# Identity products between two layers, token numbers in two parts, and a re-dealt order of the attention's compressed branch and value products

### What does this kernel compute?

```python
for layer in range(2):
    x = LN(DN_ALPHA * x + mixers[layer](x))
    x = LN(DN_ALPHA * x + hier_moe(x))

# layer 1's mixer (sparse attention), for each token and head
o_c = softmax(q @ kcmp)         @ vcmp     # compressed blocks, 15 of them
o_s = softmax(q @ k_sel, causal) @ v_sel   # at 256 tokens: all blocks are selected
o_w = softmax(q @ k_win, causal) @ v_win
out = (g0 * o_c + g1 * o_s + g2 * o_w) @ w_out

# hier_moe: top group, then the two best of its 8 experts, 32 experts in all
y[token] += w * (silu(x @ w_gate[e]) * (x @ w_up[e])) @ w_down[e]
```

### What was edited?

- Between the layers, 13 identity products are put ahead of layer 1's first transposes, and three more behind each of the two transposes, into bank 1.
- The sorted token numbers for the indirect loads are made, copied and signalled in two parts: gathers 0 and 1 wait for the first part; the second part is computed in the middle of the first expert's gate/up product.
- `blocks_sum` of the attention's compressed branch is cut into four parts, done by VectorE in units 2 to 5 rather than all in unit 3. TensorE's transposes of its result and ScalarE's evacuation go from unit 5 to unit 8.
- `values(0)` to `values(7)` come one for each unit from 9 to 16 (before: two in unit 6, one in 7, then one in every even unit); 8 to 10 stay in units 18, 20 and 22. VectorE's evacuations of finished outputs move from units 7 and 9 to 11 and 13.

```diff
@@ -197,6 +197,8 @@
 
         SC = [0, 1, 2, 6]
         OB = [5, 7, 5, 7]
+        VALUES_AT = {9: (0,), 10: (1,), 11: (2,), 12: (3,), 13: (4,), 14: (5,), 15: (6,), 16: (7,), 18: (8,), 20: (9,), 22: (10,)}
+        EVAC_AT = {11: 0, 13: 1, 17: 2}
         BLOCK_OF = [0, 0, 1, 1] + [2] * 4 + [3] * 4
 
         def pt_at(n):
@@ -413,8 +415,8 @@
                 pool.memset(xsT[:, :, NSLOT:NPAD], 0.0).then_inc(S["pads_zeroed"], 1)
                 for t in range(NT):
                     pool.wait_ge(S[f"x_stored{t}"], 16 * (L + 1))
-                pool.wait_ge(S["toks_ready"], L + 1)
                 for i in range(4):
+                    pool.wait_ge(S["toks_ready"], 2 * L + i // 2 + 1)
                     pool.indirect_dma_start(xg[i], None, x_rows[L], bass.IndirectOffsetOnAxis(ap=toks[:, i:i + 1], axis=0)).then_inc(S[f"rows_in{i}"], 16)
                 pool.wait_ge(S["offs_ready"], L + 1)
 
@@ -547,8 +549,10 @@
                         last = tr(bank[b][:, 128 * j:128 * j + 128], qz[:, t, x, j].rearrange("p u d -> p (u d)"), ident)
                     last.then_inc(S["qT_ps"], 1)
 
+                keep_clock(13)
                 for t in range(NT):
                     transpose_x(t, 3 + t)
+                    keep_clock(3, 1)
                     pe.wait_ge(S["xT_evac"], 6 + 2 * t)
                     project_in(0, t)
                 project_in(1, 0)
@@ -689,20 +693,15 @@
                     turn(n)
                     if n == 1:
                         scores_c(1)
-                    if n == 5:
+                    if n == 8:
                         pe.wait_ge(S["pc_ready"], 1)
                         for t in range(NT):
                             for x in range(2):
                                 last = tr(bank[7][:, 256 * t + 128 * x:256 * t + 128 * x + 128],
                                           pc[:, t, 8 * x:8 * x + 8].rearrange("p h c -> p (h c)"), ident)
                         last.then_inc(S["pcT_ps"], 1)
-                    if n == 6:
-                        values(0)
-                        values(1)
-                    if n == 7:
-                        values(2)
-                    if n >= 8 and n % 2 == 0:
-                        values(n // 2 - 1)
+                    for p in VALUES_AT.get(n, ()):
+                        values(p)
                     if n >= UNITS - 4:
                         pe.wait_ge(S["o_evac"], 3)
                         m = n - (UNITS - 4)
@@ -745,12 +744,15 @@
                     if c % 4 == 3:
                         last.then_inc(S["first_ps"], 1)
 
-                pe.wait_ge(S["pick_ready"], 2 * L + 2)
-                for i in range(4):
+                def tokens(i):
                     for t in range(NT):
                         last = mm(bank[1][:, 128 + i:129 + i], pick[:, t, 128 * i:128 * i + 128], tok[:, t:t + 1],
                                   start=(t == 0), stop=(t == NT - 1))
-                last.then_inc(S["toks_ps"], 1)
+                    if i % 2:
+                        last.then_inc(S["toks_ps"], 1)
+                pe.wait_ge(S["pick_ready"], 2 * L + 2)
+                tokens(0)
+                tokens(1)
 
                 def turn_rows(i):
                     pe.wait_ge(S[f"rows_in{i}"], 16 * (L + 1))
@@ -763,8 +765,10 @@
                         last.then_inc(S["gather_ps"], 1)
 
 
-                def gate_up(wg, wu, s, window=xw):
+                def gate_up(wg, wu, s, window=xw, between=None):
                     for k in range(KT):
+                        if k == 4 and between:
+                            between()
                         mm(bank[4][0:64, :], window[:, k, :], wg[:, k, :], start=(k == 0), stop=(k == KT - 1))
                         last = mm(bank[4][64:128, :], window[:, k, :], wu[:, k, :], start=(k == 0), stop=(k == KT - 1))
                     last.then_inc(s, 1)
@@ -816,9 +820,13 @@
                     scatter(S["sc_out"], end, first=first)
 
 
+                def late_tokens():
+                    pe.wait_ge(S["toks_ready"], 2 * L + 1)
+                    tokens(2)
+                    tokens(3)
                 pe.wait_ge(S["first_act"], L + 1)
                 pe.wait_ge(S["first_dve"], L + 1)
-                gate_up(arrive(EXP_BASE[L], 0, KT), arrive(EXP_BASE[L] + 1, 0, KT), S["gu_done"], xsT[:, :, 0:WIN])
+                gate_up(arrive(EXP_BASE[L], 0, KT), arrive(EXP_BASE[L] + 1, 0, KT), S["gu_done"], xsT[:, :, 0:WIN], late_tokens)
                 turn_rows(0)
                 turn_rows(1)
                 turn_rows(2)
@@ -1401,21 +1409,25 @@
                         v.tensor_tensor(vbd[:, x], bank[5][:, 64 + 64 * x:128 + 64 * x].unsqueeze(1).to_broadcast([128, 8, 64]),
                                         own.unsqueeze(2).to_broadcast([128, 8, 64]), ALU.mult).then_inc(S["vbd_ready"], 1)
 
-                def blocks_sum():
-
-                    dve.wait_ge(S["pc_exp"], 1)
-                    step(v.tensor_tensor(pc, pc, cmp_mul.unsqueeze(2).to_broadcast([128, NT, NH, NB]), ALU.mult))
-                    settle()
-                    step(v.tensor_reduce(cmx, pc, axis=AX.X, op=ALU.add))
-                    settle()
-                    step(v.tensor_scalar(cmx, cmx, TINY, None, ALU.max))
-                    settle()
-                    step(v.reciprocal(cmx, cmx))
-                    settle()
-                    dve.wait_ge(S["gl_evac"], 4)
-                    step(v.tensor_tensor(cmx, cmx, gates[:, :, :, 0], ALU.mult))
-                    settle()
-                    v.tensor_tensor(pc, pc, cmx.unsqueeze(3).to_broadcast([128, NT, NH, NB]), ALU.mult).then_inc(S["pc_ready"], 1)
+                def blocks_sum(part):
+
+                    if part == 0:
+                        dve.wait_ge(S["pc_exp"], 1)
+                        step(v.tensor_tensor(pc, pc, cmp_mul.unsqueeze(2).to_broadcast([128, NT, NH, NB]), ALU.mult))
+                    elif part == 1:
+                        settle()
+                        step(v.tensor_reduce(cmx, pc, axis=AX.X, op=ALU.add))
+                        settle()
+                        step(v.tensor_scalar(cmx, cmx, TINY, None, ALU.max))
+                    elif part == 2:
+                        settle()
+                        step(v.reciprocal(cmx, cmx))
+                        settle()
+                        dve.wait_ge(S["gl_evac"], 4)
+                        step(v.tensor_tensor(cmx, cmx, gates[:, :, :, 0], ALU.mult))
+                    else:
+                        settle()
+                        v.tensor_tensor(pc, pc, cmx.unsqueeze(3).to_broadcast([128, NT, NH, NB]), ALU.mult).then_inc(S["pc_ready"], 1)
 
                 def evac_o(B):
                     dve.wait_ge(S["pv_done"], B + 1)
@@ -1431,10 +1443,10 @@
                         own_rows()
                     if n == 1:
                         blocks_max()
-                    if n == 3:
-                        blocks_sum()
-                    if n in (7, 9, 17):
-                        evac_o((7, 9, 17).index(n))
+                    if 2 <= n <= 5:
+                        blocks_sum(n - 2)
+                    if n in EVAC_AT:
+                        evac_o(EVAC_AT[n])
                 evac_o(3)
 
             def moe(L):
@@ -1550,12 +1562,14 @@
                 step(v.tensor_reduce(rt[:, 736:737], cnt, axis=AX.X, op=ALU.max))
                 dve.wait_ge(S["first_ps"], 2 * L + 2)
                 v.tensor_copy(xsT[:, 4:8, 0:WIN], bank[3][:, 0:4 * WIN].rearrange("p (c s) -> p c s", c=4)).then_inc(S["first_dve"], 1)
-                dve.wait_ge(S["toks_ps"], L + 1)
-                v.tensor_copy(toks[:, :], bank[1][:, 128:132]).then_inc(S["toks_ready"], 1)
+                dve.wait_ge(S["toks_ps"], 2 * L + 1)
+                v.tensor_copy(toks[:, 0:2], bank[1][:, 128:130]).then_inc(S["toks_ready"], 1)
                 settle()
                 step(v.tensor_copy(offi[0:1, :], offw[0:1].rearrange("p w e -> p (w e)")))
                 settle()
                 v.tensor_copy(mxi[0:1, 0:1], rt[0:1, 736:737]).then_inc(S["offs_ready"], 1)
+                dve.wait_ge(S["toks_ps"], 2 * L + 2)
+                v.tensor_copy(toks[:, 2:4], bank[1][:, 130:132]).then_inc(S["toks_ready"], 1)
                 def times_up(h, s):
                     v.tensor_tensor(h, h, bank[5][:, :].rearrange("p (k u s) -> p k u s", k=4, u=2)[:, :, 1, :], ALU.mult).then_inc(s, 1)
 
```

### Where does the old version spend its time?

How to read it: one execution, slowest core, us unless ns; L and a number is a source line. 1 busy time by engine, 2 the same in 40 slices (tenths; PEclk the granted TensorE clock), 3 DMA queues, 4 the chain that set the end, 5 groups by cost and what they waited for, 6 DMA issues and landing times.

```text
span 1255.1 us, 14676 instructions
## 1 busy us (share of the span) xinstructions
PE 1185.5 (94%) x5574; PEld 524.1 (42%) x5574; DVE 275.7 (22%) x814; ACT 206.3 (16%) x482; POOL 83.6 (7%) x125
## 2 busy tenths in 40 slices
PE   8999999999997999987999899989999997999985
PEld 7866533333332333333446656533333332333332
DVE  3425311111111111113133635211111110111113
ACT  1401111011010100111123642110110110101101
POOL 0000100000000000000100430100000000000000
PEclk9999999999998999999999899999999998999998
DMA  9974699999999999999983026699999999999993
GB/s 352 408 321 168 255 390 422 428 429 428 428 428 427 428 428 427 431 427 398 297 271 135 1 90 252 264 415 430 429 428 429 428 429 425 428 429 428 428 429 137
DMA packets 51373, 452.54 MB, mean 361 GB/s; under 512 B 4240, under 2 KB 8400, under 8 KB 26752
## 3 DMA queue, kind: packets, MB, share of 16 engines
q1 hardware_dynamic: 47904, 440.55, 85.5%
q0 software_dynamic: 2704, 9.23, 2.2%
q10 hardware_dynamic: 720, 2.12, 0.4%
HBM read 448.74 MB, written 3.15 MB: 360 GB/s over the span
## 4 chain that ended last, share of the span: by engine, by line
PE 77%; DMA 13%; ACT 4%; DVE 4%; issue 2%; POOL 0%; SPq 0%; DVEq 0%; POOLq 0%; ACTq 0%
PE bank L768 30%; PE bank L779 14%; DMA ring<-in_l_expert_w_up 11%; PE bank L788 8%; PE bank L529 6%; PE bank L474 4%; PE bank L501 4%; ACT work L1105 2%; PE bank L492 1%; PE bank L841 1%; PE bank L655 1%; DMA work<-x_rows,ints 1%; PE bank L627 1%; PE bank L769 1%; PE bank L743 1%
## 5 line engine op out<-in xcount | busy, mean ns | idle before, releaser
L768 PE MATMUL bank<-ring,work 128*64 128x512 f32 x1024 | 456.6, 599 | 24.9 <-issue 12.8
L769 PE MATMUL bank<-ring,work 128*64 128x512 f32 x1024 | 456.8, 600 | 0.0
L768 PEld LDWEIGHTS bank<-ring,work 128*64 128x64 f32 x1024 | 136.3, 138 | 330.1 <-issue 327.8
L779 PE MATMUL bank<-ring,work 128*64 128x512 f32 x512 | 232.2, 596 | 5.9 <-DVE work L1560 5.9
L780 PE MATMUL bank<-ring,work 128*64 128x512 f32 x512 | 232.2, 597 | 0.0
L1560 DVE TENSOR_TENSOR work<-work,bank 128x256 f32<-128x256 f32 x64 | 26.9, 421 | 626.3 <-ACT work L1097 626.3
L788 PE MATMUL bank<-work 64*128 64x512 f32 x512 | 127.2, 615 | 9.9 <-DVE work L1588 2.1
L769 PEld LDWEIGHTS bank<-ring,work 128*64 128x64 f32 x1024 | 136.5, 138 | 0.0
L1101 ACT ACTIVATE work<-bank 128x512 f32<-128x512 f32 x62 | 37.0, 597 | 591.4 <-PE bank L769 591.4
L779 PEld LDWEIGHTS bank<-ring,work 128*64 128x64 f32 x512 | 70.0, 138 | 150.3 <-issue 143.5
L423 POOL COPY work<-work 128x512 f32 x62 | 38.1, 615 | 803.8 <-PE bank L769 759.8
(11 more groups left out here) (239 smaller groups left out, 738.1 us busy)
## 6 DMA issues: line engine op xcount, KB each, us to landing
ring<-in_l_expert_w_gate SPq DMA_DIRECT2D x64, 2048.0 KB, 21.6
ring<-in_l_expert_w_up SPq DMA_DIRECT2D x64, 2048.0 KB, 25.8
ring<-in_l_expert_w_down SPq DMA_DIRECT2D x64, 2048.0 KB, 28.0
ring<-in_l_w_in SPq DMA_DIRECT2D x9, 2048.0 KB, 19.7
ring<-in_l_w_out SPq DMA_DIRECT2D x2, 2048.0 KB, 20.8
ring<-in_l_w_out SPq DMA_DIRECT2D x8, 512.0 KB, 16.6
ring<-in_l_w_in SPq DMA_DIRECT2D x4, 512.0 KB, 7.6
work<-in_l_ln_g POOLq DMA_DIRECT2D x4, 512.0 KB, 10.7
```

What stands on the lines that cost most here:

```text
L768: mm(bank[4][0:64, :], window[:, k, :], wg[:, k, :], start=(k == 0), stop=(k == KT - 1))
L769: last = mm(bank[4][64:128, :], window[:, k, :], wu[:, k, :], start=(k == 0), stop=(k == KT - 1))
L779: mm(bank[6][0:64, :], hin[:, k, :], wd[:, k, 0:512], start=(k == 0), stop=(k == 3))
```

### How fast was the old version?

| | before |
|---|---|
| median of 3 runs | 1254.32 us (1253.79 to 1255.63) |
| the profiled execution | 1257.12 us |
| its span in the profile | 1255.1 us, mean granted clock 0.982 |
| TensorE busy | 1185.5 us, 94% |
| VectorE / ScalarE / GpSimd busy | 22% / 16% / 7% |
| HBM read | 448.74 MB, 360 GB/s over the span |
| chain that ended last | TensorE 77%, DMA 13%, ScalarE 4%, VectorE 4% |

### Faster or slower?

The kernel needs nearly the same time, 0.32% less.

The changed kernel took 1251.86 us at the median of 20 runs (1245.84 to 1258.84), the kernel before 1255.21 us in the 20 runs beside them (1253.24 to 1258.09). The ratio is 0.9968, 95% interval 0.9956 to 0.998: faster by 0.3%, 2.5 to 5.5 us. The medians differ by 3.4 us; the ratio stands for 4.0. The changed kernel scatters over 13 us where the kernel before scatters over 5.

A forecast was written before the change was run, and what follows sets the result against it. TensorE work in the second layer's mixer was taken as the bound, the weight stream restarting after the first gate/up product. Gains of 3.0, 2.4 and 0 sum to 5.4 us off 1254.3, less 0.5: 1249.4 us, range 1246.0 to 1252.6.

The forecast's parts named there:

- an allowance of 0.5: Whole kernel: 0.5 us taken off the summed gain of 5.4 us for the seams.
- the mechanism between the layers: Before layer 1's transposes: 13 identity products fill the 3.42 us layernorm wait and keep the clock; gain about 3.0 us.
- terms of 3.0, 2.4 and 0: Predicted gains in us: products between the layers 3.0, attention's new order 2.4, token-number split 0.
- The attention: Second layer's attention: unit 8 turned at about 705.5 instead of 712.6, end at 745.2 instead of 747.6; gain about 2.4 us.
- The split of the token numbers: First gate/up product: 0.9 us moves from ahead of it into its middle, its end stays; gain 0.
- One for one to the end: Second layer: the weight stream waits for the first gate/up product, so mixer savings reach the end nearly one for one.
- a later stage did not hide the gain: Strongest opposing case: half clock in the attention costs 5 us, DMA-bound stage hides the boundary's gain: 1256 us; slower 0.06.

### Why was the prediction right, and where its terms were off?

The forecast was 1249.4 us, range 1246.0 to 1252.6, faster with chance 0.77, from 1254.3 us before. The change gave 1251.86 us against 1255.21, a gain of 3.4 us by medians and 4.0 by the ratio, where 5.4 us less an allowance of 0.5 were summed. The direction and the mechanism between the layers were right. But with the parts put in one after the other (products between the layers, attention, split) the steps were 1.8, 0.4 and 1.9 us, for terms of 3.0, 2.4 and 0: the total is nearer than its terms, and that is luck.

**The main cause of the gain is TensorE's clock between the layers.** The step said that 13 identity products fill the 3.42 us wait for the layernorm and that the kept clock is worth 3.0 us. The mechanism held: the idle time is 0.33 us, the granted clock of the next 7 us 1.00 instead of 0.51, and the kernel before with these products alone took 1253.44 us against 1255.6 us, ratio 0.9986 (0.9974 to 0.9998), 1.8 us. Two more pairs of kernels that differ in these products alone, with other parts of the change or further identity products in both, gave 1.6 and 1.9 us. The size was off, as it came from one trace. There the stretch from the last expert's output to the first compressed scores has 100.90 us; in the four other profiles without the products it has 99.67 to 99.73 us, and 98.20 us in all six with them. The drop usually costs 1.5 us and in the trace at hand it cost 2.7: there the first transposes were slow too (1.97 us, against 1.32 in the four others and in the changed kernel). On the two levels of the clock, 1.2 and 2.4 GHz, the trace agrees with the Trainium skill, page "TensorE: Matmul & The Clock Gate", section "What's actually happening", which has no levels between them: one instruction of the gate product (512 columns) takes 0.59 us at one level and 1.06 us at the other, and the 0.79 and 0.91 us of the same timeline stand where the clock changed.

**The attention.** The step said that VectorE, not TensorE, sets the pace up to unit 8, that cutting its block sums into parts does not shorten them, that unit 8 would be turned at 705.5 us (18.2 us after the first compressed scores) and that 2.4 us come off. In the profiles this held: over the first 26 us VectorE was no less busy than before (18.9 and 17.4 us), unit 8 came after 18.6 us instead of 25.3, and the stretch is 2.1 us shorter (74.13 to 72.04 us). At the end of the kernel it did not show where it was measured without the split: the new order alone took 1254.74 us, ratio 0.9992 (0.9978 to 1.0007), and the new order together with the products between the layers 1253.3 us, ratio 0.9983, against 0.9986 with those products alone, a step of 0.4 us with overlapping intervals. Only on top of products, split and eight more identity products was it worth 5.1 us. The sum added the parts as if they were independent, and these steps speak against it; why is open. One link shows in the profiles: without the products between the layers TensorE's clock fell 3 us into the attention in four of five, and the new order there took 75.01 us; with them it fell later in all six, and the attention took 72.04 to 72.40 us with the new order (three profiles) and 73.14 to 75.09 us with the old (three).

**The split of the token numbers** was put at 0, as 0.9 us of products only move from ahead of the first gate/up product into its middle. With the split alone the kernel took 1255.86 us, ratio 0.9999, so the sum's term stands there. The reason given left out the clock. Where the eight one-column products (sixteen instructions) stand together, the clock fell behind them in five of six profiles and the stretch to the end of the gate/up product took 38.35 to 40.06 us; in two parts it fell in none of five, and the stretch took 36.97 us. The trace before happened to be the one of six without the drop (36.72 us), so it could not show it. Putting the token numbers back into one part of the changed kernel gave 1253.3 us, ratio 0.9983 (0.9973 to 0.9992): in that company the split is worth about 1.9 us, with overlapping intervals. In a third pair, with the old attention, it was worth nothing (ratios 0.9979 and 0.9983). TensorE waited up to 3.08 us for the last gathered rows in kernels with the split, but the kernel before waited 0.96 us for rows in layer 0 as well, so no price of the split can be read from these waits.

**One for one to the end.** The lead at the restart of the weight stream was 7.7 us and that of the span 7.8 us. In this pair the step held, and a later stage did not hide the gain. It is no rule: from the restart to the end eleven profiles took 454.8 to 459.1 us, as much scatter as the gain itself. The gather's wait fits the Trainium skill, page "DMA: Bandwidth & Descriptors", section "Issuing engines are not separate DMA queues", by which loads of all issuing engines share the same 16 DMA engines and interleave. That sharing caused the 3.08 us was not isolated.

**What stays open.** Eight more identity products ahead of the second expert's down product brought the changed kernel to 1248.95 us, ratio 0.9942 (five runs), but the kernel before only to 0.9992 and the kernel with the products between the layers only to 0.9979; with the old attention the same fully filled kernel had 0.9983. The attention's share is thus 5.1 us by that pair, 1.0 us by the attention alone and 0.4 us on top of the products between the layers, while no pair of profiles shows over 3.5 us. The new attention with the split but without the products between the layers was not run. Of the 7.7 us between the two profiles at the restart, 4.5 us lie in layer 1's mixer and routing; the other 3.2 us lie in layer 0, and 1.7 us of them is a clock drop at 160 us that was there before and not after. It came in two of four kernels whose instructions are the same up to that point, so it need not come from the change. How often each drop comes in the runs without a profile is not known, and with it not how the gain divides beyond the 1.8 us of the products between the layers.

### What carries over to other kernels?

One profile shows one draw of TensorE's clock. Before a stretch of low clock is priced, look at the same stretch in several executions, or in kernels that differ elsewhere: here the same drop cost 1.5 us four times and 2.7 us once, and another was missing from the one trace that was read. Harmless products in a wait on the path gave 1.6 to 1.9 us here in three pairs of kernels. A stretch that is shorter in the profile need not shorten the kernel: 2.6 us less in the attention came to 0.4 us at the end. So the parts of such a change should be measured together, and a part's share by leaving it out, not by adding stretches.

### What did the runs show of the hardware?

- TensorE's clock fell with no idle time in the profile: behind 1.9 us of sixteen instructions of one column, which follow 3.8 us of 64-column products and 2.7 us of identity products, it went to half for about 3.4 us in the timeline shown (0.72 over the 6 us from 784.5 us), and fell in five of six profiles in layer 1 and in four of six in layer 0. With eight one-column instructions there and eight more in the middle of the gate/up product it fell in none of five, in either layer.
- The 2.0 us wait ahead of the second down product, where nothing fills it, was followed by a fall in layer 0 in three of the four profiles whose clock had not fallen at the first gate/up product, and in neither of the two whose clock had. The fall cost 1.7 us (16.65 against 14.96 us). In layer 1 it was followed by a fall in none of the six.
- The 3.42 us wait between the layers was followed by a fall in all five profiles in which nothing fills it (1.5 us lost in four, 2.7 us in one), and in none of the six with the 13 identity products.
- The same instructions do not give the same falls: four kernels that are alike up to 585 us had their fall in layer 0 at 132, 134, 162 and 164 us.
